# Pacing the sparse work beside the second projection by TensorE's time

## The diff under test

Three counts of the plan differ. In `plan_down` a piece counts 1.42 in place of 1.5; a group of combining counts 0.95 of its 2.0 in place of half; dots (1.32 each) and the small steps of `weights` no longer advance the clock. The interval between gathers in this stage is 1.95 in place of 1.6. The instructions are the same; their order is another: the gathers, dots and combines of the stage stand beside 55 of the 64 pairs in place of 40.

```diff
-BESIDE_INTERVAL, UP_INTERVAL, DOWN_INTERVAL = 1.7, 2.3, 1.6
+BESIDE_INTERVAL, UP_INTERVAL, DOWN_INTERVAL = 1.7, 2.3, 1.95
...
     out = []
-    POSITION = 1.5
+    POSITION = 1.42
     now, feed.interval = feed.now, DOWN_INTERVAL
...
         while True:
             feed.issue(now, out)
-            now += 0.5 * feed.weights(now, out, turn)
-            now += feed.groups(now, out) * 0.5
-            cost = feed.dots(now, out)
-            if not cost:
+            feed.weights(now, out, turn)
+            now += feed.groups(now, out) * 0.95
+            if not feed.dots(now, out):
                 return
-            now += cost * 0.5
```

## The program it belongs to

```python
def one_block(xb):
    ...
    idx = (e1 * N_KEYS + e2).reshape(PEER_BLOCK, PEER_HEADS * PEER_TOPK)      # 128 experts for each token
    gate = jax.nn.softmax(sc, axis=-1).reshape(PEER_BLOCK, PEER_HEADS * PEER_TOPK)
    u = lp['peer_u'][idx]
    act = jax.nn.gelu(jnp.einsum('bkd,bd->bk', u, xb).astype(jnp.float32), approximate=False)
    return jnp.einsum('bk,bkd->bd', (gate * act).astype(xb.dtype), lp['peer_v'][idx])
...
x = _layernorm(DEEPNORM_ALPHA * x + gt_f * ff, lp['ln2_g'], lp['ln2_b'])
```

## The kernel as it stood

| what | value |
|---|---|
| time, median of 3 | 4104.61 us (4100.25 to 4105.84) |
| the profiled execution's own time | 4106.06 us |
| its span | 4104.2 us |
| TensorE matmul busy | 3529.2 us, 86% |
| VectorE busy | 2396.5 us, 58% |
| ScalarE busy | 1134.6 us, 28% |
| GpSimd busy | 1396.4 us, 34% |
| mean granted TensorE clock | 0.921 |
| HBM traffic over the span | 243 GB/s |

### Profiler output for the unedited kernel

How to read it: one execution, slowest core, us unless ns; L and a number is a source line. 1 busy time by engine, 2 the same in 40 slices (tenths; PEclk the granted TensorE clock), 3 DMA queues, 4 the chain that set the end, 5 groups by cost and what they waited for, 6 DMA issues and landing times.

```text
span 4104.2 us, 58484 instructions
## 1 busy us (share of the span) xinstructions
PE 3529.2 (86%) x22315; PEld 2557.5 (62%) x22315; DVE 2396.5 (58%) x4923; ACT 1134.6 (28%) x2035; POOL 1396.4 (34%) x1252
## 2 busy tenths in 40 slices
PE   6989977888988766768998998999977877899997
PEld 3778846777433664456666676777645544556786
DVE  3522242230787776772787877878646666444665
ACT  3311112232310112222326226364511111122322
POOL 0011100022025662454444443545436665543000
PEclk8999985899999895789999999999989999999999
DMA  5121151324268554858998999999999999999552
GB/s 198 62 63 49 49 202 61 132 80 140 67 205 282 168 184 167 287 174 311 327 347 326 342 343 332 353 349 354 369 328 398 387 395 382 387 392 347 171 186 80
DMA packets 382581, 1002.78 MB, mean 244 GB/s; under 512 B 36609, under 2 KB 134857, under 8 KB 374624
## 3 DMA queue, kind: packets, MB, share of 16 engines
q0 software_dynamic: 150912, 549.52, 36.6%
q1 hardware_dynamic: 231392, 449.49, 31.3%
HBM read 892.33 MB, written 106.55 MB: 243 GB/s over the span
## 4 chain that ended last, share of the span: by engine, by line
PE 33%; DMA 11%; DVE 5%; issue 2%; ACT 2%; POOL 2%; SPq 1%; DVEq 0%; ACTq 0%; POOLq 0%
PE hid_ps L3263 17%; PE kept_ps L3596 5%; PE ff_ps L2474 4%; PE score_ps L3596 4%; DMA v_raw<-in_v 3%; DMA v_rows<-in_v,idx_v 3%; PE gates_ps L3273 2%; DMA hidden_back<-hidden_saved 1%; DMA u_rows<-in_u_rows,idx_u 1%; POOL v_rows L2388 1%; DVE u_rows L2415 1%; DMA qt<-query_saved 1%; ACT first L3307 1%; DVE first L3335 1%; POOL u_rows L2377 1%
## 5 line engine op out<-in xcount | busy, mean ns | idle before, releaser
L2377 POOL DMA_INDIRECT u_rows<-in_u_rows,idx_u x512 | 622.2, 1215 | 987.1 <-DVE dots L2415 721.0
L2388 POOL DMA_INDIRECT v_rows<-in_v,idx_v x512 | 582.3, 1137 | 422.4 <-PE ff_ps L2474 211.0
L2415 DVE CUSTOM_DVE_ANT_0 u_rows<-u_rows,x_rows 128x1024 f32<-128x1024 f32 x384 | 475.6, 1253 | 85.6 <-DMA u_rows<-in_u_rows,idx_u 58.8
L3263 PE MATMUL hid_ps<-dh,u_high 128*128 128x512 f32 x1152 | 462.0, 401 | 6.2 <-DVE u_low L3346 6.2
L3263 PE MATMUL hid_ps<-dl,u_high 128*128 128x512 f32 x1152 | 461.3, 400 | 0.0
L3263 PE MATMUL hid_ps<-dh,u_low 128*128 128x512 f32 x1152 | 459.9, 399 | 0.0
L3541 ACT ACTIVATE dh<-v_raw 128x1024 fp32r<-128x1024 f32 x128 | 135.0, 1055 | 607.1 <-DMA v_raw<-in_v 334.7
L2474 PE MATMUL ff_ps<-v_rows,diag 128*8 128x512 f32 x2048 | 254.5, 615 | 44.0 <-DMA v_rows<-in_v,idx_v 43.3
L3346 DVE TENSOR_TENSOR u_low<-u_raw,u_high 128x1024 fp32r<-128x1024 f32 x144 | 176.3, 1224 | 176.4 <-ACT u_high L3288 174.9
L3263 PEld LDWEIGHTS hid_ps<-dh,u_high 128*128 128x128 f32 x1152 | 217.7, 189 | 78.0 <-issue 21.7
L3596 PE MATMUL kept_ps<-w_high,dh 128*128 128x512 f32 x640 | 263.6, 412 | 0.0
(11 more groups left out here) (586 smaller groups left out, 6792.3 us busy)
## 6 DMA issues: line engine op xcount, KB each, us to landing
u_raw<-in_u SPq DMA_DIRECT2D x128, 512.0 KB, 6.8
v_raw<-in_v SPq DMA_DIRECT2D x128, 512.0 KB, 7.1
hidden_saved<-hid SPq DMA_DIRECT2D x128, 256.0 KB
gates_saved<-gates SPq DMA_DIRECT2D x32, 1024.0 KB, 8.4
hidden_back<-hidden_saved SPq DMA_DIRECT2D x128, 256.0 KB, 8.4
g_back<-gates_saved SPq DMA_DIRECT2D x64, 320.0 KB, 12.7
slab_late<-in_w_ada SPq DMA_DIRECT2D x16, 1024.0 KB, 7.9
g_back<-gates_saved SPq DMA_DIRECT2D x32, 384.0 KB, 14.1
```

The lines of the kernel that those rows point to most:

```text
L2377: self.nc.gpsimd.indirect_dma_start(self.u[:, n % RU], None, self.io["u_rows"], bass.IndirectOffsetOnAxis(ap=index, axis=axis)).then_inc(l ...
L2388: self.nc.gpsimd.indirect_dma_start(self.v[:, n % RV], None, self.io["v"], bass.IndirectOffsetOnAxis(ap=index, axis=0)).then_inc(self.v_la ...
L2415: V.tensor_tensor_reduce(self.u[:, n % RU], self.u[:, n % RU], self.rows(i), 1.0, 0.0, ALU.mult, ALU.add, accum_out=self.dots[:, i % 2, k: ...
L3263: mm = nc.tensor.matmul(ps[b % 2][:], u[:, b % RING, k], h[:, k], start=at == 0, stop=at == 3 * KD - 1)
```

## On the chip

The edit saved 1.2% of the run time.

The changed kernel takes 4048.35 us (median of 4 runs, 4036.16 to 4060.96) against 4102.43 us for the kernel before (median of 4, with one run more than above). The ratio on record is 0.9883, 95% interval 0.9858 to 0.9909, which is a gain of about 48 us; the medians alone differ by 54. The profiled execution takes 4045.85 us, its span is 4044.0 us.

What follows compares the result with a forecast made beforehand. In the second projection, DMA engines bound the stretch with gathers, TensorE the rest. Adding 80 us to the first and taking 167 from the second gives 87 less, 4018; a few us back makes 4025 us, 8 in 10 between 3985 and 4070.

Steps and rivals of the forecast that it cites:

- The strongest way to the other side: Second projection beside gathers: a pair keeps 18.4 us, 15 pairs cost 7.3 us more each, 4214 us; slower given 0.07.
- The term that held: Second projection, stretch without gathers: 15 pairs of 11.1 us leave it, taking 167 us away.
- The folds and the normalisation of the sparse rows: Second projection after the gathers: this work should still fit beside the last 9 pairs, 100 us.
- the stretch with gathers, put at some 735 us: Second projection before the change: 268 MB, 684 us at 392 GB/s, against some 735 us taken with 40 pairs.
- for half: Second projection after the last gather: half of the DMA capacity lies idle, at 177 to 197 GB/s.
- The term that was mis-sized: Second projection, stretch with gathers: 15 more pairs of 2.1 MB at 392 GB/s add 80 us.
- a few more given back: Second projection beside gathers: a few us lost because two nearly equal limits make each other wait.
- two nearly equal limits: Second projection beside gathers, 55 pairs: 739 us asked of TensorE, 765 us of the DMA engines for 300 MB.

## Review

### Why the prediction was right, and what it missed

The predicted direction and time were right: 4025 us was forecast with a range of 3985 to 4070, and 4048.35 us came out. That it came out inside the range is owed to the width of the range too: the move of the gathers alone came to 4024.66 us, and a cost that the prediction did not have added some 20.

**The main cause is the spread.** Raising only the interval between gathers, so that they stand beside 55 of the 64 pairs instead of 40, with the old counting kept, took the kernel from 4095.21 us (the kernel before on the same chip) to 4024.66 us. The new counting with the gathers left beside 40.6 pairs took 4114.24 us. So the changed kernel gains about 70 us by the spread and gives some 20 back by the counting (24 by the medians; by the ratios to the kernel before, 0.9883 against 0.9817, whose intervals lie apart, 27).

**How the spread gains.** Beside gathers the DMA engines are full (388 GB/s before, at a share of 1.03) and TensorE is busy 625 of 741 us; after the last combine TensorE is busy 292 of 298 us and the DMA engines run at 165 GB/s. Fifteen pairs moved from the second stretch to the first bring their bytes to a place where they cost DMA time, but give back all of their TensorE time in the other. That bytes, and not only the order of the engines, set the first stretch was tested by reading only half of the columns of the value table: on the kernel before, the stretch fell from 741 to 703 us with the same work for TensorE, where the bytes alone asked for 54 us less. The strongest way to the other side, that a pair beside gathers keeps its 18.4 us whatever its share of bytes, is out by the measured stretch: a pair came to 15.6 us in the changed kernel (860 us over 55 pairs).

**The term that held.** The stretch without gathers was to lose 167 us; it lost 165 (298 to 133 us). That this came so near is in part luck: the last combine moved from pair 39.6 to 55.1, so 15.5 pairs left the stretch and not 15, which is 172 us at 11.1 us each. With the gathers moved and the old counting it lost just that (298 to 126). The folds and the normalisation of the sparse rows did fit beside the last 9 pairs. Two readings were a little off and change nothing in the sum: the stretch with gathers, put at some 735 us, is 740 by the times of its first and last matmul, and after the gathers the DMA engines stand idle for some 40% (shares of 0.57 and 0.63), not for half.

**The term that was mis-sized.** The stretch with gathers was to grow by 80 us, with a few more given back because TensorE and the DMA engines come near each other; it grew by 119 (741 to 860 us). The added bytes were right (32 MB more), the rate was not: 371 GB/s and not the 388 of before, which is 37 us. Two things make it up.

- With the gathers moved and the old counting the rate was 378 GB/s and the stretch 846 us, 105 more than before instead of 80. The prediction allowed a few us for two nearly equal limits, 739 us of TensorE and 765 us of the DMA engines. Both were sized too low: TensorE is busy 784 us there, since a pair's matmuls take 12.1 us of it beside gathers (666.10 us for 2,652 in the changed kernel, granted clock 0.96) and not the 11.1 of the last stretch at a clock of 1.00; and the stretch moves 319 MB, 823 us at 388 GB/s, and not 300 MB, mostly because 24 further transfers of 512 KB that GpSimd issues beside the 351 gathers were not in the sum. That the two limits made each other wait, and cost these 25 us, fits but is not shown. The share of packets under 2 KB also rose, from 43% to 47% (68,640 of 146,677), and no run here separates the two.
- The prediction took the counting to be free: it read the change as a spread and nothing else. The counting costs about 20 us, at 40 pairs (4114.24 against 4095.21 us) as at 55 (4048.35 against 4024.66). At 55 it shows as a new wait of TensorE for the read-back rows of finished sparse tiles: 25.4 us in the changed kernel, 4.2 with the old counting, none before the change. The longest, 14.1 us, is that of the tile finished in mid-stage. The plan sets its fold a fixed count of 7 after the order to read the rows back; the clock runs differently now (a combine advances it by 1.9 where it was 1.0, a dot no longer), and a fold can go only behind certain pieces; as it falls out, the fold stands 3 pieces after the order, where it was 5 before the change and 7 with the spread and the old counting. Another, 9.5 us near the start, has a fold that stands directly behind its read-back in all of these kernels; in the changed counting one more load stands ahead of that read-back.

With the first three folds a pair later the wait was 13.0 us, the stage 979 us instead of 992, and the time 4039.97 us. Counting the dots again gave a wait of 12.5 us, a stage of 982 us and 4043.04 us, within the noise of the changed kernel. With the old counting the stage was 972 us. The stage less this wait is 966 to 970 us in all four traces, so in them the wait is the whole cost of the counting. At 40.6 pairs it was 9.7 us, about half of the cost there. It is one trace of each kernel, and no run took the wait away altogether, so this is well supported and not proven. Which of the three counts brings it was not told apart.

Counting by TensorE also did not remove waits at the combines. TensorE waited 43.3 us for gathered rows before and 1.8 us after, but with the gathers moved and the old counting it did not wait for them either, and with the new counting beside 40.6 pairs it waited 35.3 us.

### What to carry to other kernels

Where a stretch that fills the DMA engines is followed by one that fills TensorE, spread the transfers towards where both limits are near each other, and price the move from two windows: the bytes that the moved work brings, over the rate of the full stretch, against the engine time that it leaves behind. Here 55 pairs gained over 40; whether more would gain further was not run. Price TensorE's work beside the transfers from rows of that stretch (12.1 us for a pair here, and 11.1 elsewhere), and expect a somewhat lower rate: here 378 GB/s in place of 388. A plan's clock that is retuned moves everything that hangs on it: the distance between a load's order and its first use is to be checked again, since here it fell to 3 pieces, and TensorE stood 14.1 us for the load.

### What the runs showed of the hardware

A load that takes 3.6 us when the DMA engines' share is 0.41 takes three times that beside gathers, at a share of 1.00. The 512 KB block of the value table, median us from issue to landing, in the kernel after, beside gathers and then after the last combine:

```profile
v_raw<-in_v SPq DMA_DIRECT2D x111, 512.0 KB, 10.8
```

```profile
v_raw<-in_v SPq DMA_DIRECT2D x14, 512.0 KB, 3.6
```

That fits what the Trainium skill says ("Trainium Kernel Development and Optimization", Key Constraints): transfers issued from SyncE and from GpSimd share the same 16 DMA engines. The trace agrees: beside gathers in the kernel after, the packets of GpSimd's queue took 59.7% of the 16 engines' time and those of SyncE's 40.5%, and together they moved 371 GB/s.

The rate went above a figure on record. The Trainium skill ("DMA: Bandwidth & Descriptors", Where 436 GB/s comes from) names about 358 GB/s per core as what binds transfers between HBM and SBUF; the kernel before held 388 GB/s over 741 us, and 398 in one window of 60 us. The measurement decides: for this kernel, on one core, that figure was no ceiling.
